# Streaming the moving operand of the float32r matmuls backwards, with the output columns reversed to match

### Which function is being tuned?

```python
def reference(x, mem, positions, ...):
    for layer in range(DEPTH):                      # DEPTH = 2
        if layer % 2 == 0: m = pool_nsa_mixer(x, ...)   # pooling + sparse attention heads
        else:              m = rglru_mixer(x, ...)      # gated linear recurrence
        x = layer_norm(ALPHA * x + m, ...)
        c = memory_cross_attention(x, mem, wq, wkv, wo)     # 4 heads of 256, 256 memory tokens
        x = layer_norm(ALPHA * x + c, ...)
        f = (silu(h[..., :2816]) * h[..., 2816:]) @ w_down  # h = x @ w_up
        x = layer_norm(ALPHA * x + f, ...)
    return x
# the sparse scores: s = q @ k.T for 8 query heads of 64, 2 key heads, 4 blocks of 128 queries
```

### What does the change do?

The moving operand of both matmuls is read from its last column to its first, and the output columns are written from the last to the first. The stationary operand, the order of the matmuls, their waits and all other instructions are as before. Transposes, the bf16 mask products, the recurrence gates, the compression and the products with `probsT` are not touched.

```diff
@@ passes
                 for n, (i, j) in enumerate(((0, 0), (0, 1), (1, 0))):
                     lhsT, rhs = (w[i], x[j]) if w_first else (x[j], w[i])
-                    last = nc.tensor.matmul(outp, lhsT, rhs, start=(clear and k == 0 and n == 0),
+                    last = nc.tensor.matmul(outp[:, ::-1], lhsT, rhs[:, ::-1], start=(clear and k == 0 and n == 0),
                                             stop=(k == steps - 1 and n == 2), skip_group_check=True)
@@ scores
                     for k_ in (kT_hi, kT_lo):
-                        last = nc.tensor.matmul(ps[:, b0 + hh % 2, c0:c0 + w], qT[:, hh, qb * P:(qb + 1) * P],
-                                                k_[:, BRANCHES.index(b), hh // GROUP, :w], start=False,
+                        last = nc.tensor.matmul(ps[:, b0 + hh % 2, c0:c0 + w][:, ::-1], qT[:, hh, qb * P:(qb + 1) * P],
+                                                k_[:, BRANCHES.index(b), hh // GROUP, :w][:, ::-1], start=False,
                                                 stop=(k_ is kT_lo), skip_group_check=True)
```

### Where does the old version spend its time?

The page is one execution under the profiler, slowest core; times in us unless marked ns, Lnnn a source line. Parts: engine busy times, 40 slices in busy tenths (PEclk is TensorE's granted clock), DMA queues, the critical chain, the costliest instruction groups (busy, mean ns, idle before and its releaser), DMA issues.

```text
span 1485.9 us, 21216 instructions
## 1 busy us (share of the span) xinstructions
PE 1465.3 (99%) x7750; PEld 1227.6 (83%) x7750; DVE 563.9 (38%) x948; ACT 607.4 (41%) x1224; POOL 667.9 (45%) x530
## 2 busy tenths in 40 slices
PE   8999999999999999999999999999999999999998
PEld 7888888888898888888888867788888888888886
DVE  2754883833751101100123499674453101101014
ACT  3346764344343323332234398635433323323221
POOL 5543225233464454444447534543244454444452
PEclk9999999999999999999999999999999999999999
DMA  9332114221253333332234413222133333233222
GB/s 251 93 91 65 48 51 148 73 85 55 92 173 94 91 106 93 96 101 95 97 106 130 142 55 113 100 93 100 39 110 107 93 100 99 86 105 99 96 96 92
DMA packets 115714, 147.04 MB, mean 99 GB/s; under 512 B 20535, under 2 KB 74161, under 8 KB 115633
## 3 DMA queue, kind: packets, MB, share of 16 engines
q1 hardware_dynamic: 115312, 145.87, 31.8%
q0 software_dynamic: 320, 0.08, 0.0%
HBM read 143.80 MB, written 2.10 MB: 98 GB/s over the span
## 4 chain that ended last, share of the span: by engine, by line
PE 90%; DVE 5%; ACT 2%; issue 1%; POOL 1%; DMA 1%; SPq 0%; DVEq 0%; ACTq 0%
PE ps L660 82%; PE ps L665 4%; PE ps L916 1%; PE ps L870 1%; DVE h L1814 1%; POOL w_lo L623 1%; DVE y_lo L1497 1%; DMA x_res<-in_x 1%; DVE h L1821 0%; DVE ib L1805 0%; PE ps L971 0%; DVE h L1788 0%; ACT w_hi L1115 0%; PE ps L822 0%; ACT k_hi L1406 0%
## 5 line engine op out<-in xcount | busy, mean ns | idle before, releaser
L623 POOL TENSOR_TENSOR w_lo<-w_raw,w_hi 128x512 fp32r<-128x512 f32 (+2 forms) x468 | 602.2, 1295 | 788.9 <-ACT w_hi L1115 787.1
L1115 ACT ACTIVATE w_hi<-w_raw 128x512 fp32r<-128x512 f32 (+2 forms) x468 | 280.1, 612 | 543.2 <-PE ps L660 522.1
L660 PE MATMUL ps<-fm_hi,w_hi 128*128 128x512 f32 (+1 forms) x1112 | 421.8, 379 | 1.7 <-POOL w_lo L623 1.6
L660 PE MATMUL ps<-fm_hi,w_lo 128*128 128x512 f32 (+1 forms) x1112 | 419.2, 377 | 0.0
L660 PE MATMUL ps<-fm_lo,w_hi 128*128 128x512 f32 (+1 forms) x1112 | 419.1, 377 | 0.0
L660 PEld LDWEIGHTS ps<-fm_hi,w_hi 128*128 128x128 f32 x1112 | 209.2, 188 | 41.8 <-POOL w_lo L623 2.6
L660 PEld LDWEIGHTS ps<-fm_lo,w_hi 128*128 128x128 f32 x1112 | 209.2, 188 | 38.7 <-issue 0.7
L660 PEld LDWEIGHTS ps<-fm_hi,w_lo 128*128 128x128 f32 x1112 | 209.2, 188 | 38.8
L1952 DVE TENSOR_TENSOR gf<-silu,ps 128x512 f32<-128x512 f32 x44 | 28.3, 684 | 414.9 <-ACT silu L1464 397.8
L1696 DVE SCALAR_TENSOR_TENSOR x_res<-x_res,ps 128x512 f32<-128x512 f32 x48 | 31.4, 685 | 274.2 <-PE ps L660 188.8
L660 PE MATMUL ps<-w_hi,g_hi 128*128 128x512 f32 x288 | 112.0, 389 | 0.0
(11 more groups left out here) (286 smaller groups left out, 2152.4 us busy)
## 6 DMA issues: line engine op xcount, KB each, us to landing
w_raw<-in_f_w_up SPq DMA_DIRECT2D x352, 128.0 KB, 2.1
w_raw<-in_f_w_down SPq DMA_DIRECT2D x88, 256.0 KB, 2.5
w_raw<-in_x_wkv SPq DMA_DIRECT2D x48, 256.0 KB, 3.1
w_raw<-in_o_w_in SPq DMA_DIRECT2D x40, 256.0 KB, 2.6
w_raw<-in_x_wq SPq DMA_DIRECT2D x32, 256.0 KB, 2.7
w_raw<-in_x_wo SPq DMA_DIRECT2D x32, 256.0 KB, 2.8
w_raw<-in_e_w_in SPq DMA_DIRECT2D x24, 256.0 KB, 3.0
w_raw<-in_o_w_out SPq DMA_DIRECT2D x20, 256.0 KB, 2.8
```

What stands on the lines that cost most here:

```text
L623: nc.gpsimd.tensor_tensor(lo[:, :n], w_raw[:, c % RING, :n], hi[:, :n].bitcast(F32), ALU.subtract).then_inc(w_split, 1)
L660: last = nc.tensor.matmul(outp, lhsT, rhs, start=(clear and k == 0 and n == 0), stop=(k == steps - 1 and n == 2), skip_group_check=True)
L1115: nc.scalar.activation(w_pair(c)[0][:, :n], w_raw[:, s, :n], ACT.Copy).then_inc(w_rounded, 1)
```

### What were the times without the change?

| | before |
|---|---|
| median of 3 runs | 1486.46 us (1486.43 to 1488.71) |
| span of the profiled execution | 1485.9 us |
| TensorE, matmul | 1465.3 us busy, 99% |
| TensorE, weight loads | 1227.6 us busy, 83% |
| GpSimd | 667.9 us busy, 45% |
| ScalarE | 607.4 us busy, 41% |
| VectorE | 563.9 us busy, 38% |
| DMA | 99 GB/s mean |

### Faster or slower?

The kernel now needs 2.0% more time.

| | before | after |
|---|---|---|
| median | 1487.21 us (4 runs, 1486.43 to 1488.71) | 1517.56 us (4 runs, 1516.3 to 1517.71) |
| ratio | | 1.0197, 95% interval 1.0184 to 1.0209 |
| span of the profiled execution | 1485.9 us | 1515.8 us |
| start to start, 512 columns (mean, waits left out) | 226.9 ns | 233.4 ns |
| start to start, 256 columns (mean, waits left out) | 119.6 ns | 118.4 ns |

The kernel is slower by 30 us, 2%. The distances are worked out from the start times of all products in the two traces; distances of 245 ns and more at 512 columns, and of 135 ns and more at 256, hold a wait and are left out. There are 5184 products of 512 columns and 1200 of 256.

What follows compares the result with a forecast made beforehand. TensorE was taken to bound the kernel, mostly through the split products. With one column per cycle backwards and the 13 ns per product unchanged, the terms summed to 0 us: 1486.5 us expected, range 1455 to 1525 us.

Steps and rivals of the forecast that it cites:

- Whatever a product gains or loses goes straight into the end: TensorE products: TensorE busy 1465.3 of 1485.9 us, other waits far smaller, so per-instruction changes reach the end time.
- some 5,400 products' worth: Split products: 1218 us of the chain at 0.226 us each, so each nanosecond per product is 5.4 us.
- The sum is 0 us: All changed products: one column per cycle holds backwards, leftover is the change of weights; time stays 1486.5 us, chance 0.48.
- The 13 ns: Each product: time left over beyond one column per cycle at 2.4 GHz, taken as change of weights, not an address effect.
- The way to end slower: Output written backwards accumulates less smoothly in PSUM: 5 ns more per product, 1513 us; slower by over 0.2% had chance 0.26.
- The way to end faster: Leftover per product shrinks: 3 ns less gives 1470 us, all 13 less 1416 us; faster by over 0.2%, chance 0.26.
- The chance of 0.26 for slower and 0.48 for no change: Whole kernel time: slower by over 0.2% 0.26, within 0.2% 0.48, faster by over 0.2% 0.26.
- contention with other engines: Follow-up rival, bare matmuls: DMA, ScalarE and GpSimd traffic causes the cost, so directions are alike there; no chance given.
- the far end as the place where the stream starts: Follow-up rival, product reads: only stream start and end matter; 64-column blocks, last first, stay near 1517 us; no chance given.
- that the backward read meets the load of the next weights: Follow-up rival, bare matmuls: same weights or fewer stationary columns bring directions closer than 6.4 ns or part them; no chance given.

### Why the prediction held in its range and missed in its likeliest case

The main cause: TensorE takes longer to read the moving float32r operand from SBUF from the last column to the first. Products of 512 columns start 233.4 ns apart instead of 226.9 ns, there are 5184 of them, and they bound the kernel, so 33 us are lost and 1.5 us come back at 256 columns. With only the read backwards the kernel took 1517.12 us, the full loss; with only the write backwards it took 1487.36 us, none of it. With both streams in blocks of 64 columns, last block first and forwards inside, it took 1487.35 us, and in blocks of 16 it took 1516.95 us. So it is the descending order over short distances that costs, not the far end as the place to start.

The range of 1455 to 1525 us held the time, 7 us below its upper end. That is width and some luck: the way to a longer time that it priced was the write into PSUM, which has no share in the loss.

- **"Whatever a product gains or loses goes straight into the end": right.** Of 31.8 us worked out per product, 29.9 us arrived in the span. Summed over the kernel, no kind of wait of TensorE grew by more than 0.3 us; its idle time fell from 20.6 to 18.1 us. The count behind it, some 5,400 products' worth, came from the chain's share and treated all products alike. There are 5184 products of 512 columns, which lost 6.4 ns each, and 1200 of 256, which gained 1.2.

- **"The sum is 0 us", the likeliest case, on the condition that one column per cycle holds backwards and that the rest does not depend on addresses: this step failed.** The rows before contained only one direction, so they could not say. The 13 ns that a product takes beyond its columns depend on the order of the read. The granted clock was 1.00, the level of 2.4 GHz, up to the last product in both kernels; there 512 columns are 213.3 ns: forwards 13.6 ns are left over, backwards 20.1. For 256 columns, 106.7 ns, it is 12.9 forwards and 11.7 backwards. Bare matmuls say the same: forwards 13.3 ns are left over at 256, 320, 384 and 512 columns alike (16.0 at 448), backwards 11.7, 13.3, 17.8 and 20.0. It is an address effect after all: with the same weights loaded each time from the same place the directions stayed 6.7 ns apart, and forward float32r reads that began one column later were 236.6 ns apart instead of 226.7.

- **The way to end slower, 5 ns more per product and 1513 us: near in size, wrong in its reason, so the nearness is luck.** Measured were 6.4 ns per 512-column product, and 1517.56 us. I put it down to the output written backwards into PSUM. The write alone changed nothing: 227.0 ns per product against 226.9, ratio 0.9999 (0.9989 to 1.0008). The Trainium skill, "PSUM — Partial Sum Buffer", Specifications, has any non-contiguous access pattern slow matmuls significantly. The runs show no such slowing on the output side for a step of minus one, and none for an output taken in blocks of 64 columns (226.9 ns, 1487.35 us). What other steps do there no run shows.

- **The way to end faster, fewer of the 13 ns: it exists and is small.** At 256 columns the products read backwards start 1.2 ns sooner. Over 1200 such products that is 1.5 us, against a loss of 33 us in the 512-column ones that do most of the work. At 320 columns, measured with bare matmuls, both directions took 146.7 ns; at 384 it was 173.3 forwards and 177.8 backwards.

- **The chance of 0.26 for slower and 0.48 for no change** counted on a stream whose speed does not depend on its direction. Two other explanations fell in the runs: contention with other engines (bare matmuls lost the same, 233.3 ns against 226.7, with all engines idle but TensorE), and the far end as the place where the stream starts (blocks of 64 from the far end cost nothing). A third is open: that the backward read meets the load of the next weights, which runs beside it. Weights of 64 and of 32 columns brought the directions to 3.3 and 1.7 ns of each other, mostly by a slower forward read, and no run leaves the loads out.

What stays open is the mechanism inside the read. Two more rows bear on it. The load of the weights lasts 188 ns for float32r and 98 ns for bf16, and a bf16 column has half the bytes; bf16 matmuls were 216 ns apart in both directions, and which of the two spares them is not shown. And where forward and backward float32r reads took turns, the mean was 233.5 ns and not halfway, so a read also depends on the one before it. The Trainium skill, "SBUF — State Buffer", under Door 1 (the DMA port swizzle), speaks of 16-byte lines within which consecutive accesses are at full bandwidth. The trace agrees so far that reversing two or four float32r columns cost nothing (226.7 ns). That does not explain why blocks of 2, 4 or 16 columns in descending order cost 6.7 ns, blocks of 64 nothing, and 16 columns backwards inside ascending blocks 40 ns (266.7 ns). That pattern is measured; its cause isn't. The size of the extra in its dependence on the number of columns is also only measured, not derived.

### What carries over to other kernels?

Stream float32r moving operands of 512 columns in ascending order, from a start that has been measured: here the start of a tile at a multiple of 2048 bytes was the fastest of six. Where another order is needed, keep whole blocks of 64 columns ascending (226.7 ns, the plain value), or put the permutation into the PSUM side, where a full reversal was free (226.7 ns). In a kernel that is 99% busy on TensorE, compare the start-to-start distance of one product in both forms with a few dozen bare matmuls: 6.4 ns in 227 was 30 us at the end, and the bare matmuls gave it to within 0.2 ns. An access pattern with the same elements and the same instruction count is not for that reason the same cost.

### What did the runs show of the hardware that I had not expected?

- A bf16 product of 512 columns starts 216 ns after the one before, a float32r product 227 ns at best. With nothing else running, the 11 ns go with the type, whose weight loads are longer too (188 against 98 ns).
- Forward float32r reads depend on where they start: 227.0 ns from the start of the tile, 236.6 ns one column later, 233.3 two later, 231.7 four later, 228.9 sixteen later and 232.4 thirty-two later. The backward read lay between 233.3 and 236.7 ns in all of these; one column late it was the faster of the two (235.6 against 236.6 ns).
- Fewer stationary columns do not help: forwards 230.0 ns with 96 and with 64 columns and 231.6 ns with 32, against 227.0 with all 128.
- Columns read backwards in ascending blocks of 16 took 266.7 ns, the slowest order of all that were measured.
- At 192 columns and below the stream is no longer what counts: 192 columns and 128 columns both took 112 ns, in either direction. At 256 it was 120.0 ns forwards.
